# A hybrid attention and expert trunk on one core: two trunk slots instead of three, and the first sets' loads among the last trunk blocks

## The chip, the cores and the metric

The kernel runs on one core of one Trainium2 chip. The metric is the device time of one execution in microseconds.

## The reference

Two layers over 256 tokens of width 1024, all in float32. Each adds to x the output of three token mixers behind one input projection, and then a mixture of 32 experts of which each token takes two:

```python
for l in range(DEPTH):                                   # 2
    h = rmsnorm(x, attn_norm_g[l])
    z = h @ w_in[l]                                      # 1024 x 6408
    ... = split_cols(z, IN_SIZES)
    o_a = dsa_mixer(...); o_b = mla_mixer(...); o_c = chunk_band_mixer(...)
    g = sigmoid(gl)
    mix = g[0]*(o_a @ w_proj_a[l]) + g[1]*(o_b @ w_proj_b[l]) + g[2]*(o_c @ w_proj_c[l])
    x = x + mix @ w_out[l]
    x = x + hier_moe(rmsnorm(x, ffn_norm_g[l]), w_group[l], b_group[l], w_router[l], b_router[l],
                     w_gate[l], w_up[l], w_down[l])      # 32 experts, 1024 -> 256 -> 1024
return rmsnorm(x, final_norm_g)
```

## The kernel before

All weights come from HBM once, 2 MB at a time, into `ring`, six slots of 128 x 4096 floats, and into four more places of that size, `extra0` to `extra3`, that lie over tensors whose use is over.

**Trunk.** Per layer 18 blocks (`NT`): 0 to 3 the token-wise columns (512, 512, 388, 388 wide), 4 to 6 the queries, keys and values of mixer c, 7 to 12 the gates, 13 to 15 the projections, 16 and 17 the output matrix. Block i lies in slot i % 3 (`WAYS` = 3). It is used in two halves, n = 2i and 2i+1, of 24 products over two token tiles. For each half ScalarE makes the high part (`high_part`, line 1339, into `w_hi`, which lies in slot 4), GpSimd the low part (`low_part`, line 697, into `w_lo`, slot 5), and TensorE multiplies hi x hi, lo x hi and hi x lo (line 750 is the helper of all its products). `w_hi` and `w_lo` hold two halves each, even and odd n. The high part of half n waits until TensorE is through with half n-2; the semaphore `hi_made` counts high parts, `lo_made` low parts, `half_ps` the halves that TensorE is through with. A slot is free when the low part of the second half of its block is made.

**Experts.** Eight sets of four experts, in the order 0, 7, 1, 2, ..., 6; each has 8 MB of gate and up weights in four places (a slot or an extra each) and 4 MB of down weights (slots 4 and 5). Sets 0, 1, 3, 5 use ring slots 0 to 3, sets 7, 2, 4, 6 the extras. A set of `BY_CHUNKS` (0, 6, 7) is laid out by chunks of its rows, so that a quarter of its products needs one place only. Per set TensorE gathers the token rows (`gather`), multiplies with gate and up weights in quarters (`gate_up`), turns the hidden rows (`turn_hidden`), multiplies with the down weights (`down_of`: four experts in four column groups of 32, so each step is four products) and adds back (`combine`). The down weights of set 7, the last in time, come in halves into slots 1 and 2 (`down_last`).

**Queues.** SP issues nearly all transfers, in program order, and stands at a wait with all that is behind it. In the trunk, block i waits for `lo_made` of block i-3 (line 595). Behind block 5 goes one place of set 1 into slot 3 (`HELD_SLOT`, line 599). After block 17 follows `held_set()` in the order of `FIRST_SET`: extra0, extra3, extra1, slot 0, extra2, slots 1 and 2, then hT, slots 4 and 5, the two pieces named junk (keysT, zkv) and yg (lines 621 to 645). Lines 672 and 670 issue the gate and up loads of the later sets, 677 their downs, 656 and 662 the last downs. GpSimd's queue has the routing bias (`rbias`, line 692, the first transfer), the latent up-projections (`wup`, line 713) and the relative bias (`cbias`, line 714). SP's slot waits of the next layer's blocks 0, 1, 2 are for the last set that used the slot.

Of the kernel before, what the change touches and what calls it, by code (L numbers as in the profile page):

```python
# [27 lines left out]
P = 128  # L28
L = 2
# [37 lines left out]
B_CQ, B_CK, B_CV, B_GL, B_PROJ, B_WO = 4, 5, 6, 7, 13, 16  # L67
PROJ_ORDER = "cba"
HALVES = 2 * NT
WAYS = 3  # L70
HELD_SLOT = 3
HELD_BEHIND = 5

# [2 lines left out]

EXTRA = 4

FIRST_SET = ["extra0", "extra3", "extra1", 0, "extra2", 1, 2, "hT", 4, 5, "junk", "yg"]
GU_SLOT = [0, 1, 2, 3]  # L80
D_SLOT = [4, 4, 5, 5]
LAST_D_SLOT = [1, 2]
# [44 lines left out]
def build(nc, a):  # L127
    ctx = ExitStack()
    with ctx:
# [158 lines left out]
        def keys(qt):  # L288
# [16 lines left out]
        SLOT_LOADS = [TRUNK_IN_SLOT[s] + len(IN_RING) - (s == 3) + 2 * (s == LAST_D_SLOT[0]) if s < 4 else NG - 1  # L305
                      for s in range(RING)]
        slot_in = [sig(f"slot_in{s}", SLOT_LOADS[s], 16) for s in range(RING)]
        pieces_in = sig("pieces_in", 4, 16)
# [230 lines left out]
        def _(sp):  # L539
# [29 lines left out]
            for l in range(L):  # L569
# [6 lines left out]

                    return t.rearrange("p (e n) -> p e n", e=XG)

                for i in range(0 if l else 1, NT):
                    s = i % WAYS  # L580
                    if i >= WAYS:
                        sp.wait_ge(lo_made, at(lo_made, l, 2 * (i - WAYS) + 2))
                    elif l:
                        if s == LAST_D_SLOT[0]:
                            sp.wait_ge(down_half, at(down_half, l - 1))
                        elif s == LAST_D_SLOT[1]:
                            sp.wait_ge(down_ps, at(down_ps, l - 1))
                        else:
                            sp.wait_ge(gu_ps, at(gu_ps, l - 1, used_up(IN_RING[-1], s)))
                    n = KC * width(i) if i < B_PROJ else BLK  # L590
                    if i == 0:
                        sp.dma_start(ring[:, s, 0:c], stream[l * PER_LAYER, :, 0:c]).then_inc(first_in, 16)
                        sp.dma_start(ring[:, s, c:n], stream[l * PER_LAYER, :, c:n]).then_inc(slot_in[s], 16)
                        continue
                    sp.dma_start(ring[:, s, 0:n], stream[l * PER_LAYER + i, :, 0:n]).then_inc(slot_in[s], 16)
                    if i == HELD_BEHIND:
                        if l:
                            sp.wait_ge(gu_ps, at(gu_ps, l - 1, used_up(IN_RING[-1], HELD_SLOT)))
                        sp.dma_start(slot(HELD_SLOT), stream[l * PER_LAYER + NT + PER_SET + HELD_SLOT]).then_inc(slot_in[HELD_SLOT], 16)

                def down_pair(g, b, half):

                    i = g * PER_SET + (l * PER_LAYER + NT + XG + b)
                    pair = stream[bass.ds(i, 1)].rearrange("b p (c n) -> p (b c) n", c=4)
                    return pair[:, :, half * 512:(half + 1) * 512]

                def held_set():

                    for s in FIRST_SET:
                        if s in ("extra0", "extra1", "extra2", "extra3"):  # L610
                            n = int(s[-1])
                            if n == 0:
                                sp.wait_ge(half_ps, at(half_ps, l, 2 * B_PROJ))
                                sp.wait_ge(score_ps, at(score_ps, l))
                            elif n == 1:
                                sp.wait_ge(o_lo_made, at(o_lo_made, l))
                            elif n == 2:
                                sp.wait_ge(half_ps, at(half_ps, l, 2 * B_WO))
                            else:
                                sp.wait_ge(proj_used, at(proj_used, l, 8))  # L620
                            sp.dma_start(room_of(extra[n][:]), piece_of_set(NG - 1, n)).then_inc(extra_in[n], 16)
                            continue
                        if s == "hT":
                            sp.wait_ge(half_ps, at(half_ps, l))
                            sp.dma_start(hTf.rearrange("p (e n) -> p e n", e=2),
                                         piece_of_set(0, 3)[:, 0:2, :]).then_inc(pieces_in, 16)
                            continue
                        if s == "junk":
                            sp.wait_ge(sums_act, at(sums_act, l))
                            for k, place in enumerate((kf, zf)):  # L630
                                sp.dma_start(place, piece_of_set(0, 3)[:, 3, k * 512:(k + 1) * 512]).then_inc(pieces_in, 16)
                            continue
                        if s == "yg":
# [3 lines left out]
                        if s >= 4:  # L637
                            sp.wait_ge(half_ps, at(half_ps, l))
                        else:
                            i = NT - 1 - (NT - 1 - s) % WAYS  # L640
                            sp.wait_ge(lo_made, at(lo_made, l, 2 * i + 2))
                        if s < 3:
                            sp.dma_start(room_of(ring[:, s, :]), piece_of_set(0, s)).then_inc(slot_in[s], 16)
                        else:
                            sp.dma_start(slot(s), stream[l * PER_LAYER + NT + s]).then_inc(slot_in[s], 16)

                def one_set(g, first, last):
                    if first:
                        held_set()
                        return  # L650
                    if last:
                        to = LAST_D_SLOT[0]
# [36 lines left out]
        def _(pool):  # L689
            pool.memset(st[:, 40:44], -0.5).then_inc(pool_const, 1)  # L690
            pool.wait_ge(pool_const, at(pool_const, 0, 1))
            pool.dma_start(rbias[:], a["rbias"].rearrange("l n -> (l n)").partition_broadcast(P)
                           .rearrange("p (l n) -> p l n", l=L)).then_inc(rbias_in, 16)
            def low_part(l, n):

                pool.wait_ge(hi_made, at(hi_made, l, n + 1))
# [10 lines left out]
            for l in range(L):  # L707
# [40 lines left out]
        def _(pe):  # L748
# [226 lines left out]
            def down_of(l, g):  # L975

                pe.wait_ge(hidT_sb, at(hidT_sb, l, turn_of(g) + 1))
                if g:
                    pe.wait_ge(yg_sb, at(yg_sb, l, 2 * g))
                for pair in range(2):  # L980
                    pe.wait_ge(slot_in[4 + pair], at(slot_in[4 + pair], l, g + 1))
                w = [slot(4 + pair).rearrange("p (e f n) -> p e f n", e=2, f=2) for pair in range(2)]
                for half in range(2):
                    for f in range(2):
                        for j in range(XG):
                            ins = mm(ps[j * SLOTS:(j + 1) * SLOTS, 4 + half, :], hidT[:, f, j * SLOTS:(j + 1) * SLOTS],
                                     w[j // 2][:, j % 2, f, half * 512:(half + 1) * 512], f == 0, f == 1)
                    ins.then_inc(down_ps if half else down_half, 1)

            def down_last(l, g, half):  # L990

# [1113 lines left out]
```

## Time and profile before

| | us |
|---|---|
| median of 3 runs | 925.83 (923.83 to 926.45) |
| the profiled execution | 924.72 |
| its span, first to last instruction | 922.9 |
| TensorE busy | 818.6 (89%) |
| GpSimd, VectorE, ScalarE busy | 341.8, 345.1, 288.1 |
| mean rate of the DMA engines | 306 GB/s |
| mean granted TensorE clock | 0.959 |

Times in the profile are us from the start of the span. A chain row gives start, length and what the chain ran through; a window row the busy time of each engine in it, then the granted clock, the DMA share and the rate.

### The profile page before, as it was taken

To read this page: it belongs to the slowest core of one execution; us is meant where nothing else is said; L and a number is where in the kernel's file an instruction comes from. 1 tells how busy PE (TensorE), PEld (TensorE's weight loads), DVE (VectorE), ACT (ScalarE), POOL (GpSimd) and SP (SyncE) were. 2 spreads that over 40 slices of the span, in tenths; PEclk is the share of its full clock that TensorE was granted. 3 is DMA by queue.
4 is the path that set the end of the run, shared out by engine and by line. 5 is a ranking of instruction groups with operands and counts; after the bars stand their busy time and mean duration, and the time that the engine had idled before them with its cause. 6 is when DMAs were issued, how large, how long until landed. Compare 5 with 4: busy or idle time off the path is not lost.

```text
span 922.9 us, 11722 instructions
## 1 busy us (share of the span) xinstructions
PE 818.6 (89%) x4882; PEld 561.7 (61%) x4882; DVE 345.1 (37%) x643; ACT 288.1 (31%) x447; POOL 341.8 (37%) x103
## 2 busy tenths in 40 slices
PE   5999999999999968677799999999999998657966
PEld 4899888788864333323279987877888543133312
DVE  2069636515142321112141994553333332121213
ACT  4353655634311000000164355555443001000002
POOL 4888455688600000000078873476873000000000
PEclk9999999999999998899899999999999999888878
DMA  9685222447999999999977622244499999999995
GB/s 341 254 347 184 92 92 92 182 153 311 410 423 428 404 430 427 427 423 413 403 304 294 238 108 92 94 180 148 178 409 418 421 429 413 425 427 428 414 413 191
DMA packets 34793, 282.86 MB, mean 306 GB/s; under 512 B 2592, under 2 KB 2976, under 8 KB 20912
## 3 DMA queue, kind: packets, MB, share of 16 engines
q1 hardware_dynamic: 33984, 277.82, 74.6%
q0 software_dynamic: 752, 4.23, 1.3%
q8 instruction: 42, 0.69, 0.3%
q14 instruction: 15, 0.12, 0.0%
HBM read 280.99 MB, written 1.05 MB: 306 GB/s over the span
## 4 chain that ended last, share of the span: by engine, by line
PE 68%; DMA 18%; DVE 4%; ACT 3%; POOL 3%; issue 2%; SPq 1%; DVEq 0%; POOLq 0%; ACTq 0%
PE ps L750 65%; DMA ring<-in_stream 14%; DMA extra<-in_stream 4%; POOL w_lo L697 3%; DVE gates L1786 1%; PE ps L1203 1%; ACT w_hi L1339 1%; DVE xn L1840 1%; DVE xn L1759 0%; ACT ps L1450 0%; ACT gates L1339 0%; SPq L672 0%; PE ps L815 0%; ACT zkv L1339 0%; PE ps L900 0%
## 5 line engine op out<-in xcount | busy, mean ns | idle before, releaser
L697 POOL TENSOR_TENSOR w_lo<-ring,w_hi 128x2048 fp32r<-128x2048 f32 (+1 forms) x72 | 324.1, 4507 | 134.5 <-ACT w_hi L1339 134.5
L1339 ACT ACTIVATE w_hi<-ring 128x2048 fp32r<-128x2048 f32 (+1 forms) x72 | 134.7, 1871 | 140.1 <-PE ps L750 132.6
L750 PE MATMUL ps<-w_hi,hT_hi 128*128 128x512 f32 (+1 forms) x352 | 116.3, 396 | 2.8 <-ACT w_hi L1339 2.8
L750 PE MATMUL ps<-w_hi,hT_lo 128*128 128x512 f32 (+1 forms) x352 | 111.3, 381 | 0.0
L750 PE MATMUL ps<-w_lo,hT_hi 128*128 128x512 f32 (+1 forms) x352 | 87.9, 381 | 0.9 <-POOL w_lo L697 0.9
L750 PE MATMUL ps<-gates,keysT 128*128 128x512 f32 x128 | 67.2, 655 | 21.5 <-issue 8.7
L1550 ACT ACTIVATE keysT<-ps 128x256 f32<-128x256 f32 x16 | 6.2, 385 | 246.6 <-PE ps L750 246.6
L1981 DVE TENSOR_TENSOR x<-x,ps 128x512 f32<-128x512 f32 x56 | 38.5, 688 | 110.0 <-PE ps L750 109.1
L713 POOL DMA_DIRECT2D wup<-in_up x2 | 1.2, 612 | 206.5 <-PE ps L750 203.8
L750 PEld LDWEIGHTS ps<-w_hi,hT_hi 128*128 128x128 f32 x352 | 66.2, 191 | 16.0 <-ACT w_hi L1339 3.2
L742 POOL DMA_DIRECT2D ring<-in_final_gain x1 | 0.6, 617 | 203.1 <-PE ps L750 203.1
L750 PEld LDWEIGHTS ps<-wup,xn 128*128 128x128 f32 x528 | 63.6, 197 | 16.0 <-issue 15.6
L750 PEld LDWEIGHTS ps<-w_lo,hT_hi 128*128 128x128 f32 x352 | 65.2, 188 | 13.1 <-POOL w_lo L697 1.8
L750 PEld LDWEIGHTS ps<-w_hi,hT_lo 128*128 128x128 f32 x352 | 65.7, 189 | 11.5 <-issue 0.5
L750 PE MATMUL ps<-ring,gates 128*32 128x512 f32 x480 | 57.8, 630 | 16.4 <-DMA ring<-in_stream 16.4
L750 PE MATMUL ps<-extra,gates 128*32 128x512 f32 x384 | 50.6, 673 | 24.3 <-DMA extra<-in_stream 24.3
L750 PE MATMUL ps<-wup,xn 128*128 128x128 f32 (+1 forms) x528 | 68.3, 288 | 1.4 <-DVE wup L1652 1.4
L750 PE MATMUL ps<-ring,zkv 128*32 128x512 f32 x448 | 53.8, 623 | 14.5 <-DMA ring<-in_stream 8.8
L750 PEld LDWEIGHTS ps<-gates,keysT 128*128 128x128 f32 x128 | 23.5, 202 | 62.6 <-issue 34.4
L1954 DVE SCALAR_TENSOR_TENSOR keysT<-keysT,ps 128x256 f32<-128x256 f32 x16 | 6.7, 422 | 135.7 <-ACT keysT L1550 135.6
L750 PEld LDWEIGHTS ps<-ring,gates 128*32 128x32 f32 x480 | 15.9, 116 | 55.1 <-issue 54.9
L750 PEld LDWEIGHTS ps<-extra,gates 128*32 128x32 f32 x384 | 12.9, 121 | 59.5 <-issue 44.7
(240 smaller groups left out, 1176.7 us busy)
## 6 DMA issues: line engine op xcount, KB each, us to landing
ring<-in_stream SPq DMA_DIRECT2D x88, 2048.0 KB, 13.4
extra<-in_stream SPq DMA_DIRECT2D x32, 2048.0 KB, 24.4
ring<-in_stream SPq DMA_DIRECT2D x8, 1024.0 KB, 19.0
ring<-in_stream SPq DMA_DIRECT2D x4, 1552.0 KB, 12.1
ring<-in_stream SPq DMA_DIRECT2D x8, 512.0 KB, 12.3
wup<-in_up POOLq DMA_DIRECT2D x2, 1280.0 KB, 12.1
hT<-in_stream SPq DMA_DIRECT2D x2, 1024.0 KB, 7.6
x<-in_x SPq DMA_DIRECT2D x2, 512.0 KB, 5.4
```

The costliest lines, as they stand in the source:

```text
L697: pool.tensor_tensor(part_of(w_lo, n), raw_half(n), part_of(w_hi, n).bitcast(F32), ALU.subtract).then_inc(lo_made, 1)
L713: pool.dma_start(wup[:], a["up"][l]).then_inc(up_in, 16)
L742: pool.dma_start(fgain, a["final_gain"].partition_broadcast(P)).then_inc(fgain_in, 16)
L750: return pe.matmul(out, lhsT, rhs, start=start, stop=stop)
L1203: ins = pe.transpose(ps[:, 4 + kt, pos * P:(pos + 1) * P], probs[:, pos, kt * P:(kt + 1) * P], ident)
L1339: return act.activation(out, in_, ACT.Copy, scale=scale)
L1550: act.activation(th, ps[:, 6 if is_last(g) else 2, 0:FE], ACT.Tanh, scale=0.5).then_inc(tanh_sb, 1)
L1786: ins = V.scalar_tensor_tensor(out, r, w, out, ALU.mult, ALU.add)
L1840: V.tensor_tensor(probs[:, :, 0:n], probs[:, :, 0:n], r, ALU.mult).then_inc(probs_sb, 1)
L1954: V.scalar_tensor_tensor(th, th, 1.0, ps[:, bank, 0:FE], ALU.add, ALU.mult).then_inc(silu_sb, 1)
L1981: V.tensor_tensor(xs, xs, ps[:, bank + half, :], ALU.add).then_inc(x_added, 1)
```

## The change

- `WAYS` is 2: trunk blocks alternate between slots 0 and 1, and block i waits for `lo_made` of block i-2. The next layer's blocks 0 and 1 wait for slots 0 and 1; block 2 is no longer loaded ahead.
- Slot 2 is not used by the trunk. Set 0's place there is loaded behind block 5, after set 1's place in slot 3.
- `held_set(places)` is called behind the trunk blocks: extra0 behind block 15, extra1 and extra3 behind block 16, the rest behind block 17. Slots 4 and 5 are loaded in halves: "high", the halves that even n used, when half 34 is through, and "rest" after half 35. So `slot_in[4]` and `slot_in[5]` count one more, and `down_of` waits for g + 2.
- The issue of the routing bias moves from the start of GpSimd's program to behind wup and cbias of layer 0, ahead of the first low part.
- Set 6's downs use `down_by_pairs`: all products of the first two experts, then all of the last two, each pair behind its own wait. Its second quarter now stands ahead of the first `combine` of set 5, and its third ahead of the second.

```diff
-WAYS = 3
+WAYS = 2
-FIRST_SET = ["extra0", "extra3", "extra1", 0, "extra2", 1, 2, "hT", 4, 5, "junk", "yg"]
+BEHIND_BLOCK = {NT - 3: ["extra0"], NT - 2: ["extra1", "extra3"], NT - 1: ["extra2", 0, 1, "high", "hT", "rest", "junk", "yg"]}
...
+                        if s == "high" or s == "rest":
+                            sp.wait_ge(half_ps, at(half_ps, l, HALVES - 1 if s == "high" else HALVES))
+                            c = slice(0, BLK // 2) if s == "high" else slice(BLK // 2, BLK)
+                            for n in range(4, 6):
+                                sp.dma_start(ring[:, n, c], stream[l * PER_LAYER + NT + n, :, c]).then_inc(slot_in[n], 16)
+                            continue
+                        i = NT - 1 - (NT - 1 - s) % WAYS
+                        sp.wait_ge(lo_made, at(lo_made, l, 2 * i + 2))
+                        sp.dma_start(room_of(ring[:, s, :]), piece_of_set(0, s)).then_inc(slot_in[s], 16)
...
                     sp.dma_start(ring[:, s, 0:n], stream[l * PER_LAYER + i, :, 0:n]).then_inc(slot_in[s], 16)
                     if i == HELD_BEHIND:
                         if l:
                             sp.wait_ge(gu_ps, at(gu_ps, l - 1, used_up(IN_RING[-1], HELD_SLOT)))
                         sp.dma_start(slot(HELD_SLOT), stream[l * PER_LAYER + NT + PER_SET + HELD_SLOT]).then_inc(slot_in[HELD_SLOT], 16)
+                        if l:
+                            sp.wait_ge(down_ps, at(down_ps, l - 1))
+                        sp.dma_start(room_of(slot(2)), piece_of_set(0, 2)).then_inc(slot_in[2], 16)
+                    held_set(BEHIND_BLOCK.get(i, ()))
...
-            pool.dma_start(rbias[:], a["rbias"].rearrange("l n -> (l n)").partition_broadcast(P)
-                           .rearrange("p (l n) -> p l n", l=L)).then_inc(rbias_in, 16)
...
                 pool.dma_start(cbias[:].rearrange("p h t -> p (h t)"), a["rel"][l]).then_inc(cb_in, 16)
+                if not l:
+                    pool.dma_start(rbias[:], a["rbias"].rearrange("l n -> (l n)").partition_broadcast(P)
+                                   .rearrange("p (l n) -> p l n", l=L)).then_inc(rbias_in, 16)
                 low_part(l, 0)
...
+            def down_by_pairs(l, g):
+
+                pe.wait_ge(hidT_sb, at(hidT_sb, l, turn_of(g) + 1))
+                pe.wait_ge(yg_sb, at(yg_sb, l, 2 * g))
+                for pair in range(2):
+                    pe.wait_ge(slot_in[4 + pair], at(slot_in[4 + pair], l, g + 2))
+                    w = slot(4 + pair).rearrange("p (e f n) -> p e f n", e=2, f=2)
+                    for half in range(2):
+                        for f in range(2):
+                            for e in range(2):
+                                j = 2 * pair + e
+                                ins = mm(ps[j * SLOTS:(j + 1) * SLOTS, 4 + half, :], hidT[:, f, j * SLOTS:(j + 1) * SLOTS],
+                                         w[:, e, f, half * 512:(half + 1) * 512], f == 0, f == 1)
+                        if pair:
+                            ins.then_inc(down_ps if half else down_half, 1)
...
                 gate_up(l, g, 0)
+                gate_up(l, g, 1)
                 combine(l, g - 1, 0, 6)
-                gate_up(l, g, 1)
+                gate_up(l, g, 2)
                 combine(l, g - 1, 1, 6)
-                gate_up(l, g, 2)
                 gate_up(l, g, 3)
                 turn_hidden(l, g)
-                down_of(l, g)
+                down_by_pairs(l, g)
```

## Rows read from the trace of the kernel before

**Rows 1.** The page, part 4: shares of the chain that ended last.

```profile
PE 68%; DMA 18%; DVE 4%; ACT 3%; POOL 3%; issue 2%; SPq 1%; DVEq 0%; POOLq 0%; ACTq 0%
```

**Rows 2.** The chain of waits, first 20 us: start us, us, what.

```profile
2.68 8.40 DMA ring<-in_stream
...
14.46 4.61 POOL w_lo L697
```

**Rows 3.** The chain of waits in layer 0's expert stage; that issue's two landings.

```profile
314.48 0.33 SPq L677
...
DMA to landing us min/median/max: 8.0/10.7/13.4
```

**Rows 4.** Windows: us, each engine's busy time, clock, DMA share, GB/s; layer 0's expert stage.

```profile
215.00:255.00 40.00, 40.00 (x200) 33.39 (x199) 13.99 (x23) 16.25 (x20) 27.59 (x7) 1.00 1.01 404
255.00:315.00 60.00, 55.68 (x448) 30.86 (x447) 21.08 (x69) 7.07 (x16) 0.56 (x1) 0.97 1.01 424
315.00:320.00 5.00, 4.08 (x12) 1.51 (x16) 2.14 (x4) 0.08 (x1) 0.00 (x0) 1.00 0.91 344
```

**Rows 5.** Windows of 1 us at the start of the kernel.

```profile
4.00:5.00 1.00, 0.00 (x0) 0.00 (x0) 0.00 (x0) 0.00 (x0) 0.00 (x0) 1.00 2.01 155
5.00:6.00 1.00, 0.49 (x3) 0.53 (x4) 0.00 (x0) 0.61 (x2) 0.00 (x0) 1.00 0.10 4
```

**Rows 6.** Groups by line of GpSimd, 0 to 60 us: busy us, mean ns.

```profile
L692 POOL DMA_DIRECT2D rbias<-in_rbias x1 | 0.7, 701 | 0.4 <-POOL st L690 0.4
```

**Rows 7.** SP's loads into ring, 60 to 203 us; last line: the same, 505 to 665.

```profile
L595 SPq DMA_DIRECT2D ring<-in_stream x10: 327/328/328, 61.9 to 202.5; - x10
...
DMA to landing us min/median/max: 7.6/7.7/8.0
...
DMA to landing us min/median/max: 7.5/7.7/9.0
```

**Rows 8.** Timeline of GpSimd, 39 to 57 us, and of ScalarE: start us, us, instruction.

```profile
39.92 7.13 POOL L697 TENSOR_TENSOR w_lo<-ring,w_hi 128x1552 fp32r<-128x1552 f32 x2 [2.51 <-ACT w_hi L1339]
48.73 8.17 POOL L697 TENSOR_TENSOR w_lo<-ring,w_hi 128x1552 fp32r<-128x1552 f32 x2 [1.68 <-ACT w_hi L1339]
...
50.27 1.92 ACT L1339 ACTIVATE w_hi<-ring 128x2048 fp32r<-128x2048 f32 x1 [1.62 <-PE ps L750]
...
72.67 1.92 ACT L1339 ACTIVATE w_hi<-ring 128x2048 fp32r<-128x2048 f32 x1 [3.36 <-PE ps L750]
```

**Rows 9.** Timeline of TensorE, half 8: the first low products.

```profile
56.95 1.22 PE L750 MATMUL ps<-hT_hi,w_lo 128*128 128x256 f32 x8 [0.24 <-POOL w_lo L697]
```

**Rows 10.** Timeline of ScalarE and GpSimd, halves 34 and 35 of layer 0.

```profile
235.72 1.92 ACT L1339 ACTIVATE w_hi<-ring 128x2048 fp32r<-128x2048 f32 x1 [2.14 <-PE ps L750]
241.16 1.92 ACT L1339 ACTIVATE w_hi<-ring 128x2048 fp32r<-128x2048 f32 x1 [3.52 <-PE ps L750]
...
237.71 4.61 POOL L697 TENSOR_TENSOR w_lo<-ring,w_hi 128x2048 fp32r<-128x2048 f32 x1 [1.73 <-ACT w_hi L1339]
```

**Rows 11.** Timeline of SP, 205 to 258 us; landing of yg's piece, issued at 257.4.

```profile
213.65 6.12 SPq L621 DMA_DIRECT2D extra<-in_stream  x3
...
236.01 12.14 SPq L643 DMA_DIRECT2D ring<-in_stream  x2
...
DMA to landing us min/median/max: 15.5/15.5/15.5
```

**Rows 12.** Timeline of TensorE, end of layer 1, and the landing of set 6's downs.

```profile
888.23 3.64 PE L750 MATMUL ps<-extra,gates 128*32 128x512 f32 x16 [3.17 <-DMA extra<-in_stream]
...
898.10 5.02 PE L750 MATMUL ps<-ring,zkv 128*32 128x512 f32 x32 [4.06 <-DMA ring<-in_stream]
...
903.83 3.70 PE L750 MATMUL ps<-gates,keysT 128*128 128x512 f32 x8 [0.34 <-ACT gates L1339]
907.46 3.64 PE L750 MATMUL ps<-ring,hT 128*32 128x512 f32 x32
...
DMA to landing us min/median/max: 18.2/20.5/22.8
```

More of the change, by code:

```diff
@@ L304, in build @@
         cb_in = sig("cb_in", 1, 16)
-        SLOT_LOADS = [TRUNK_IN_SLOT[s] + len(IN_RING) - (s == 3) + 2 * (s == LAST_D_SLOT[0]) if s < 4 else NG - 1
+        SLOT_LOADS = [TRUNK_IN_SLOT[s] + len(IN_RING) - (s == 3) + 2 * (s == LAST_D_SLOT[0]) if s < 4 else NG
                       for s in range(RING)]
@@ L577, in room_of, with held_set @@
                     return t.rearrange("p (e n) -> p e n", e=XG)
[L579 to L609, printed above, removed]
+                def held_set(places):
+                    for s in places:
                         if s in ("extra0", "extra1", "extra2", "extra3"):
@@ L636, in held_set @@
                             continue
-                        if s >= 4:
-                            sp.wait_ge(half_ps, at(half_ps, l))
-                        else:
[L640 to L645, printed above, removed]
+                        if s == "high" or s == "rest":
[4 more added lines that the diff above has]
+                            continue
@@ new lines, in held_set @@
+                        i = NT - 1 - (NT - 1 - s) % WAYS
+                        sp.wait_ge(lo_made, at(lo_made, l, 2 * i + 2))
+                        sp.dma_start(room_of(ring[:, s, :]), piece_of_set(0, s)).then_inc(slot_in[s], 16)
+                for i in range(0 if l else 1, NT):
+                    s = i % WAYS
+                    if i >= WAYS:
+                        sp.wait_ge(lo_made, at(lo_made, l, 2 * (i - WAYS) + 2))
+                    elif l:
+                        if s == LAST_D_SLOT[0]:
+                            sp.wait_ge(down_half, at(down_half, l - 1))
+                        else:
+                            sp.wait_ge(gu_ps, at(gu_ps, l - 1, used_up(IN_RING[-1], s)))
+                    n = KC * width(i) if i < B_PROJ else BLK
+                    if i == 0:
+                        sp.dma_start(ring[:, s, 0:c], stream[l * PER_LAYER, :, 0:c]).then_inc(first_in, 16)
+                        sp.dma_start(ring[:, s, c:n], stream[l * PER_LAYER, :, c:n]).then_inc(slot_in[s], 16)
+                        continue
+                    sp.dma_start(ring[:, s, 0:n], stream[l * PER_LAYER + i, :, 0:n]).then_inc(slot_in[s], 16)
+                    if i == HELD_BEHIND:
+                        if l:
+                            sp.wait_ge(gu_ps, at(gu_ps, l - 1, used_up(IN_RING[-1], HELD_SLOT)))
+                        sp.dma_start(slot(HELD_SLOT), stream[l * PER_LAYER + NT + PER_SET + HELD_SLOT]).then_inc(slot_in[HELD_SLOT], 16)
+                        if l:
+                            sp.wait_ge(down_ps, at(down_ps, l - 1))
+                        sp.dma_start(room_of(slot(2)), piece_of_set(0, 2)).then_inc(slot_in[2], 16)
+                    held_set(BEHIND_BLOCK.get(i, ()))
@@ L647, in one_set, with down_pair @@
+                def down_pair(g, b, half):
+                    i = g * PER_SET + (l * PER_LAYER + NT + XG + b)
+                    pair = stream[bass.ds(i, 1)].rearrange("b p (c n) -> p (b c) n", c=4)
+                    return pair[:, :, half * 512:(half + 1) * 512]
                 def one_set(g, first, last):
                     if first:
-                        held_set()
                         return
@@ L980, in down_of @@
                 for pair in range(2):
-                    pe.wait_ge(slot_in[4 + pair], at(slot_in[4 + pair], l, g + 1))
+                    pe.wait_ge(slot_in[4 + pair], at(slot_in[4 + pair], l, g + 2))
                 w = [slot(4 + pair).rearrange("p (e f n) -> p e f n", e=2, f=2) for pair in range(2)]
@@ L988, in down_of @@
                     ins.then_inc(down_ps if half else down_half, 1)
+            def down_by_pairs(l, g):
+                pe.wait_ge(hidT_sb, at(hidT_sb, l, turn_of(g) + 1))
+                pe.wait_ge(yg_sb, at(yg_sb, l, 2 * g))
+                for pair in range(2):
+                    pe.wait_ge(slot_in[4 + pair], at(slot_in[4 + pair], l, g + 2))
+                    w = slot(4 + pair).rearrange("p (e f n) -> p e f n", e=2, f=2)
[7 more added lines that the diff above has]
+                            ins.then_inc(down_ps if half else down_half, 1)
             def down_last(l, g, half):
```

## The prediction

> **What bounds the kernel now.** I read the page first: TensorE carries 68% of the chain that ended last and DMA 18%, so two limits alternate [rows 1]. The chain in order of time says where. The start waits for a DMA of 8.40 us, then for GpSimd's first low part (14.46 to 19.07) [rows 2], and from then on the trunk runs on TensorE. The expert stage goes on in TensorE until the SP issue at 314.48 and is DMA afterwards [rows 3]; layer 1 repeats this. The windows explain it: the transfers are saturated from 215 us on (404 GB/s), yet at 315 to 320 they drop to 344 GB/s, because SP stood at the wait for set 1's down products and the queue ran empty [rows 4]. So in each layer the stream becomes the bound only from an issue that TensorE's own path releases. The reader is to keep this in mind: bytes moved ahead of that issue buy nothing by themselves.
>
> The sum is made against the profiled execution, 924.72 us (span 922.9 plus 1.8 around it). The median of the runs is 925.83, 1.1 more; I carry the difference over.
>
> **Routing bias.** Before the change it is the first transfer of GpSimd's queue. Its packets run from about 4 us: in that microsecond the engines are more than fully busy at 155 GB/s, in the next they move 4 GB/s, while the first weight half, issued at 2.68, is still queued [rows 5]. Against some 425 GB/s [rows 4] that is (425-155+425-4)/425 = 1.6 us of lost transfer, directly in front of the DMA that heads the chain. Without it the first half should land 1.6 us sooner. Bounds: 0 (start-up of x's transfers, not the bias) to -2.0; I take **-1.6**. Moved, its issue costs GpSimd 0.70 us [rows 6] behind wup and cbias and ahead of the first low part, which TensorE waits for until 19.1 [rows 2]: **+0.7** (0.6 to 0.8), in layer 0 alone. Its packets then go last in GpSimd's queue, under block 2, which has room, as the next part shows. The reader of the bias is the routing at about 250 us.
>
> **Ring of two in the early trunk.** Block i is now issued when the low part of block i-2 is made. A lone 2 MB block lands 7.6 to 8.0 us after issue, 7.7 in the middle (10 loads) [rows 7]. The 388-wide blocks 2 and 3 take the issue times that 3 and 4 have now, and their high parts start some 8 us after them, so they land in time (block 3 with little to spare, 0.5 us in layer 0 and none in layer 1). Block 4 doesn't: it would be issued at the end of the low part of half 5, 39.92 + 3.58 = 43.5, and land at 51.3. Its high part starts at 50.27 now and the low part at 48.73 + 3.57 = 52.3, directly behind it [rows 8]. TensorE already waits 0.24 us for that low part, until 56.95 [rows 9]. So the 1.0 us by which the block is late goes through: **+1.0 in each layer** (0.8 to 1.2). Behind block 5 now go two held pieces of 2 MB. Block 5 lands at 60.0, the pieces at 4.95 us each (2.1 MB at 424 GB/s [rows 4]) at 69.9, block 6 at 74.9, while its high part starts at 72.67 now [rows 8] and at 73.7 with the delay already there. A high part is made 3.5 us before TensorE takes it up and the low part 1.2 us after that (half 34 shows the pattern [rows 10]); a half of 24 products lasts 241.16 - 235.72 = 5.4 us, 0.23 each, and this block's halves have 16 of them ahead of the low ones, 3.6 us, so 2.4 us of room. Late by 1.2: nothing (up to +0.5). From block 7 to 15 the gap from issue to need is 9.5 us and more.
>
> The Trainium skill, page DMA: Bandwidth & Descriptors, section Anatomy of one DMA, gives, for GpSimd's path, 2.0 us plus bytes over 436 GB/s, which an estimate makes 6.8 us for such a block. With that, block 4 would land at 50.3 and the +1.0 would vanish. The loads here don't agree: 7.6 us is the shortest of ten [rows 7]. The result that it would give is a rival below.
>
> **End of the trunk.** The pieces of sets 0 and 7 go between blocks 15, 16 and 17. Block 15 is issued at 202.5 [rows 7] instead of block 16, and nothing is ahead of it: lands 210.3. Behind it queue extra0, block 16 (213.2), extra1, extra3 and block 17 (224.1), at 404 GB/s 5.2 us each [rows 4]. SP's new waits ahead of block 17 (extra1's for the low part of the last output, extra3's for the eighth product used) end by 219.8, where the third of the issues that begin at 213.65 is done now [rows 11], so SP is at block 17 in time. But its data come fifth behind block 15's: extra0 215.5, block 16 220.9, then 226.1, 231.3, 236.5. The high part of half 34 starts at 235.72 now and its low part is made at 242.3 [rows 10]; TensorE starts half 34 at 241.16, where ScalarE is released for half 35, and needs the low part after 8 products, 1.8 us later, at 243.0. Late by 0.9 against a room of 0.7: **+0.2 per layer** (0 to 1.3).
>
> What does the interleaving give back? From 236.5: extra2 241.7, slot 0 246.9. Then the queue is empty, because slot 1 is free only at 247.8: it lands 255.5, and with the four halves of slots 4 and 5, hT, keysT, zkv and yg (15.6 us at 5.2 us per 2 MB) the last piece is there at 271.1. Now it lands at 257.4 + 15.5 = 272.9 [rows 11]. A lead of 1.8 us. TensorE doesn't wait for that piece, and the lead shrinks again before the stream becomes the bound: the issue at 314.48 is TensorE's, and its first transfer lands 8.0 us later now [rows 3], where 7.7 is the least to expect. The lead beyond that only makes the hole before it longer. **-0.3 per layer** (0 to -0.7).
>
> **Set 6.** Layer 1: its down weights, issued at 874.8 and 875.2, land 18.2 and 22.8 us later, pair 0 at 893.0 and pair 1 at 898.0. Now all 32 instructions start after pair 1, at 898.10, and take 5.02 us; the same 32 take 3.64 where TensorE was busy just before [rows 12]. The difference, 1.4 us, is the clock after the idle time: the last quarter before it took 3.64 us for 16 instructions, as long as 32 take elsewhere, so 1.2 GHz in place of 2.4. By pairs, half of the work goes ahead. But it is no half: four products of a step use four column groups of 32 at once, two use two. Eight instructions take 3.64/4 = 0.91 us; a 128-column one of the same 512 columns takes 3.70/8 = 0.46 alone [rows 12], so two behind each other on one group already take 0.91. I therefore price a step of a pair like a full step: pair 0 costs 3.64 and, being first after the idle time, 1.4 more, that is 5.0; pair 1 then costs 3.64. Layer 1: pair 0 can start at 893.1 if the hidden rows are there, else at 894.5, where they are now; it ends at 898.1 to 899.5, pair 1 at 901.7 to 903.1, against 903.1 now: 0 to -1.3, taken **-0.6**. The second combine moved behind the third quarter fills some of the idle time before the last quarter, which ran at the low level; so the hidden rows may come sooner. Layer 0 has the same wait of some 5 us between the hidden rows and pair 1, and its last quarter ran less slowly, so that more of it can be used: **-1.0** (+0.3 to -1.4). That the clock gets no better for pair 0's work gives the bound on the other side, +0.8 in each.
>
> The Trainium skill, page TensorE: Matmul & The Clock Gate, part 3 on packing small matmuls, has tiles run concurrently with a span of one matmul plus about 4 ns per tile. By that a step of two is as long as one of four, as the rows of single products suggest; it speaks against splitting by pairs, and the rival below prices it.
>
> **Sum.** Layer 0: -1.6 + 0.7 + 1.0 + 0.2 - 0.3 - 1.0 = -1.0. Layer 1: 1.0 + 0.2 - 0.3 - 0.6 = +0.3. Together -0.7: 924.0 profiled, **925.1** for the median.
>
> **Rivals.**
> (a) The stream bounds the whole expert stage, and the lead of 1.8 us per layer is kept: 2 x (1.8 - 0.3) less, 922.1. For it: 404 to 424 GB/s from 215 us on. Against: the drop at 315 [rows 4].
> (b) Slower: lone blocks land after 9.0 us, not 7.7, when every second one is awaited so closely. In layer 1 one of eleven took 9.0 [rows 7]. Block 4 and block 17 are each 1.3 later in each layer, and there is no room left for either: 4 x 1.3 = 5.2 more, 930.3. It decides from about 8.7 us on. Against it stand the ten loads [rows 7].
> (c) Pair 0 delays pair 1 at the low clock: +0.8 in place of -1.0 and -0.6, so 3.2 more, 928.3.
> (d) The bias held nothing up: 925.1 + 1.6 = 926.7. For it: x's own transfers start slowly.
> (e) Blocks land 0.9 us sooner than the rows have it: no late block 4, 2 x 0.9 less, and no +0.2: 922.9.
> That the change doesn't do what it says is not likely here: the order of issues is written out, and the waits follow.
>
> **How the numbers follow.** Forecast 0.50, (a) 0.13, (b) 0.08, (c) 0.12, (d) 0.12, (e) 0.05. A measurement can tell about 0.3%, 2.8 us, from no change. Faster by more than that (under 923.1): (a), (e) and 0.05 of the forecast's own spread, 0.23. Slower (over 928.6): (b) and a little of (c), 0.11. The same: 0.66. The range takes in (a) and (c) with some of the bounds and leaves out (b): 921.5 to 928.7.
>
> **What would show it.** Right: the first high part near 9.5 us in place of 11.1; a wait for DMA ahead of the high part of half 8 in both layers, and TensorE waiting 1.2 us for its low part; an issue of set 2's downs within 1 us of 314.5; a fresh drop of GB/s just before it; and pair 0's 16 instructions taking over 3.5 us. Wrong: a transfer rate without a gap from 215 to 450 us and an earlier issue (then (a)); waits for blocks 16, 17 or 6 of over 1 us ((b)); set 6's downs ending later than before ((c)).

## The result, and the profile after

The changed kernel takes **928.65 us** (median, 924.83 to 931.41), the kernel before beside it 925.81 (923.83 to 928.92): a ratio of 1.0027 [1.0018, 1.0037], 2.8 us slower. The forecast was 925.1, that is 0.7 faster; the change is slower instead, and clear of noise, though the time lies inside the stated range, at its upper end. The profiled execution took 929.68 us (span 927.9), 4.96 more than the one before. It is 1.0 above its kernel's median, the one before 1.1 below its own, and without that 2.8 is left.

**The start.** The chain of waits of the changed kernel (start us, us, what), for [rows 2]:

```profile
2.67 7.40 DMA ring<-in_stream
...
13.54 0.53 POOL rbias L715
...
14.09 4.59 POOL w_lo L696
```

The first weight half lands 1.0 sooner, the bias's issue (0.53, and 0.1 more in the issue of wup) now stands ahead of the low part, and that begins 0.37 sooner in all. The windows, for [rows 4, 5] (us, five engines' busy time, clock, DMA share, GB/s):

```profile
4.00:5.00 1.00, 0.00 (x0) 0.00 (x0) 0.00 (x0) 0.00 (x0) 0.00 (x0) 1.00 0.99 379
5.00:6.00 1.00, 0.54 (x3) 0.57 (x4) 0.00 (x0) 0.65 (x2) 0.00 (x0) 1.00 0.92 341
...
215.00:216.00 1.00, 1.00 (x6) 0.82 (x5) 0.89 (x2) 0.00 (x0) 1.00 (x1) 1.00 0.55 188
...
215.00:255.00 40.00, 38.79 (x184) 31.66 (x183) 13.07 (x21) 14.90 (x17) 27.91 (x7) 1.00 0.89 357
...
315.00:320.00 5.00, 3.50 (x21) 0.99 (x13) 1.38 (x2) 0.97 (x2) 0.00 (x0) 1.00 0.94 349
```

At 4 to 6 us most of the lost transfer is back (379 and 341 GB/s, where 155 and 4 were). From 215 to 255 the stream moves less than before (357 against 404 GB/s), and TensorE is no longer busy all of the time (38.79 of 40).

**High parts that a block's landing released.** ScalarE's timeline, the rows whose releaser is a DMA behind the first blocks, for [rows 8, 10] (layer 0's halves 8, 12 and 34; layer 1's halves 6, 8, 12 and 34). In brackets stands how long the engine was idle before the row, and what ended that:

```profile
50.74 1.92 ACT L1357 ACTIVATE w_hi<-ring 128x2048 fp32r<-128x2048 f32 x1 [2.54 <-DMA ring<-in_stream]
...
75.45 1.92 ACT L1357 ACTIVATE w_hi<-ring 128x2048 fp32r<-128x2048 f32 x1 [5.73 <-DMA ring<-in_stream]
...
237.93 1.92 ACT L1357 ACTIVATE w_hi<-ring 128x2048 fp32r<-128x2048 f32 x1 [3.90 <-DMA ring<-in_stream]
...
495.99 1.50 ACT L1357 ACTIVATE w_hi<-ring 128x1552 fp32r<-128x1552 f32 x1 [2.48 <-DMA ring<-in_stream]
...
504.89 1.92 ACT L1357 ACTIVATE w_hi<-ring 128x2048 fp32r<-128x2048 f32 x1 [2.58 <-DMA ring<-in_stream]
...
530.02 1.91 ACT L1357 ACTIVATE w_hi<-ring 128x2048 fp32r<-128x2048 f32 x1 [6.13 <-DMA ring<-in_stream]
...
692.39 1.92 ACT L1357 ACTIVATE w_hi<-ring 128x2048 fp32r<-128x2048 f32 x1 [3.75 <-DMA ring<-in_stream]
```

Before, none of these seven waited for a DMA. What TensorE loses by them (its timeline, the low products of halves 8 and 34 of layer 0, and of half 34 of layer 1), for [rows 9]:

```profile
57.38 1.22 PE L752 MATMUL ps<-hT_hi,w_lo 128*128 128x256 f32 x8 [1.10 <-POOL w_lo L696]
...
244.57 1.19 PE L752 MATMUL ps<-w_lo,mix_hi 128*128 128x512 f32 x4 [1.21 <-POOL w_lo L696]
...
248.33 0.60 PE L817 MATMUL ps<-cst,x 128*128 128x128 f32 x4
...
699.02 1.20 PE L752 MATMUL ps<-w_lo,mix_hi 128*128 128x512 f32 x4 [1.06 <-POOL w_lo L696]
```

The row at 248.33 is the first of the products that turn x behind the trunk. In the kernel before it began at 246.34, so layer 0's trunk ends 2.0 us later: -0.4 from the start, +0.9 at half 8, nothing at half 12, **+1.5 at half 34**. In layer 1 the same comparison (702.78 against 697.74, that is 5.0, of which 2.3 was there at the layer's start) adds nothing at half 6, 0.95 at half 8, 0.45 at half 12 and **1.3 at half 34**. There the high part starts 1.6 later than the delay already there would have it; TensorE loses less, since it had some room.

**SP's queue ahead of half 34**, for [rows 11] (layer 0's timeline; the last three rows are the landings of block 16, extra1 and block 17 behind their issues at 213.61, 214.93 and 224.50):

```profile
213.61 0.33 SPq L633 DMA_DIRECT2D ring<-in_stream  x1
214.93 4.69 SPq L593 DMA_DIRECT2D extra<-in_stream  x2
224.50 0.34 SPq L633 DMA_DIRECT2D ring<-in_stream  x1
...
DMA to landing us min/median/max: 9.2/9.2/9.2
...
DMA to landing us min/median/max: 13.0/13.0/13.0
...
DMA to landing us min/median/max: 13.4/13.4/13.4
```

So block 16 lands at 222.8, extra1 at 227.9, block 17 at 237.9. Extra0, issued at 203.37, landed at 215.8. Between it and block 16 lie 7.0 us, not one transfer's 5.1. The window from 215 to 216 above, at 188 GB/s, shows a part of that hole.

**Set 2's downs**, for [rows 3]: SP's timeline and the landing in either layer.

```profile
316.49 0.80 SPq L678 DMA_DIRECT2D ring<-in_stream  x2
...
770.86 0.80 SPq L678 DMA_DIRECT2D ring<-in_stream  x2
...
DMA to landing us min/median/max: 9.6/9.6/9.6
...
DMA to landing us min/median/max: 9.8/9.8/9.8
```

The issue is 2.0 later in layer 0, as the trunk's end is, and its landing 1.6 more. In layer 1 it is 5.2 later, and its landing 1.8 more. **Set 6**, for [rows 12], TensorE's timeline in both layers:

```profile
446.04 8.51 PE L752 MATMUL ps<-ring,zkv 128*32 128x512 f32 x32 [1.13 <-DMA ring<-in_stream]
...
894.53 1.92 PE L752 MATMUL ps<-extra,gates 128*32 128x512 f32 x16 [1.26 <-DMA extra<-in_stream]
...
899.53 8.44 PE L752 MATMUL ps<-ring,zkv 128*32 128x512 f32 x32 [1.15 <-DMA ring<-in_stream]
```

The rows of 8.51 and 8.44 us hold both pairs. Pair 1 landed at 450.9 and 904.3 and the downs end 3.6 us behind it in both; before, it was 5.2 and 5.1. The last quarter of layer 1 takes 1.92 us in place of 3.64.

### The profile page after: what moved, and what is told of

It reads as the page before. It is cut to its first block, busy times and chain, and to the rows that moved or that the text cites. A ratio compares the mean times of both kernels' runs of the same rounds, so it can differ in the third digit from the quotient of the medians.

```text
span 927.9 us, 11725 instructions
## 1 busy us (share of the span) xinstructions
PE 825.7 (89%) x4882; PEld 562.4 (61%) x4882; DVE 334.3 (36%) x643; ACT 287.6 (31%) x447; POOL 341.2 (37%) x103
## 4 chain that ended last, share of the span: by engine, by line
PE 61%; DMA 20%; POOL 6%; ACT 5%; DVE 5%; issue 2%; SPq 1%; DVEq 0%; POOLq 0%; ACTq 0%
PE ps L752 59%; DMA ring<-in_stream 11%; DMA extra<-in_stream 9%; POOL w_lo L696 6%; ACT w_hi L1357 2%; DVE gates L1804 1%; PE ps L1221 1%; DVE xn L1858 1%; ACT gates L1357 0%; DVE xn L1777 0%; ACT ps L1468 0%; DVE x L1999 0%; ACT zkv L1357 0%; PE ps L817 0%; PE ps L1106 0%
## 5 line engine op out<-in xcount | busy, mean ns | idle before, releaser
L752 PE MATMUL ps<-gates,keysT 128*128 128x512 f32 x128 | 69.3, 673 | 21.7 <-issue 9.0
L752 PE MATMUL ps<-ring,gates 128*32 128x512 f32 x480 | 60.2, 651 | 16.6 <-DMA ring<-in_stream 16.6
L752 PEld LDWEIGHTS ps<-w_hi,hT_lo 128*128 128x128 f32 x352 | 65.8, 189 | 11.5 <-issue 0.5
L752 PE MATMUL ps<-extra,gates 128*32 128x512 f32 x384 | 46.7, 630 | 23.7 <-DMA extra<-in_stream 23.7
L752 PE MATMUL ps<-ring,zkv 128*32 128x512 f32 x448 | 60.6, 611 | 8.0 <-ACT zkv L1357 5.7
## 6 DMA issues: line engine op xcount, KB each, us to landing
extra<-in_stream SPq DMA_DIRECT2D x32, 2048.0 KB, 24.3
hT<-in_stream SPq DMA_DIRECT2D x2, 1024.0 KB, 10.1
```

What stands on the lines that cost most here:

```text
L752: return pe.matmul(out, lhsT, rhs, start=start, stop=stop)
```

## The experiments

The first four ran together, beside a kernel before of 926.9.

**1. The routing bias alone.** The kernel before with

```diff
-            pool.dma_start(rbias[:], a["rbias"].rearrange("l n -> (l n)").partition_broadcast(P)
-                           .rearrange("p (l n) -> p l n", l=L)).then_inc(rbias_in, 16)
...
                 pool.dma_start(cbias[:].rearrange("p h t -> p (h t)"), a["rel"][l]).then_inc(cb_in, 16)
+                if not l:
+                    pool.dma_start(rbias[:], a["rbias"].rearrange("l n -> (l n)").partition_broadcast(P)
+                                   .rearrange("p (l n) -> p l n", l=L)).then_inc(rbias_in, 16)
                 low_part(l, 0)
```

> The kernel before with the routing bias moved behind wup and cbias, nothing else. Theory A (trunk blocks arrive late and cost the time; bias and set 6 gain): the first high part starts at 10.1 us as in the changed kernel, the move costs GpSimd 0.6 us ahead of the first low part, so 0.4 to 0.5 us less in all, ratio 0.9995. Theory B (the bias held nothing up in front of the first weights): first high part at 11.1 us as before, and 0.6 us more.

Measured: 926.0, ratio 0.9996 [0.9984, 1.0008]. Its chain has the first weights at 7.46 us after 2.68, and

```profile
14.15 4.59 POOL w_lo L695
```

so the low part starts 0.3 sooner. The two effects of the move nearly cancel.

**2. The ring alone.** The changed kernel with the bias at the start again, and set 6's order and downs as before.

> The changed kernel with the bias at its old place and set 6 as before: two slots, slot 2's piece behind block 5, the pieces among blocks 15 to 17 and the halves of slots 4 and 5 are left. Theory A: half 8 waits for block 4 (0.9 us in each layer), half 34 for block 17 (1.5 us in each), half 12 of layer 1 for block 6 (0.4), together 5.3 us more than before, ratio 1.0057, and the issue of set 2's downs 2.4 us later in layer 0 than before. Theory C (the trunk's delay is partly hidden by the stream, and it is the stream that lost 1.5 us at each of two or three landings): the trunk's part counts less, ratio under 1.004, and late landings in the expert stage with no late issue.

Measured: 933.05, ratio 1.0073 [1.0039, 1.0106]. ScalarE's row of half 34 in layer 0, and the landing of set 2's first down piece:

```profile
238.27 1.92 ACT L1356 ACTIVATE w_hi<-ring 128x2048 fp32r<-128x2048 f32 x1 [3.33 <-DMA ring<-in_stream]
...
DMA to landing us min/median/max: 11.4/11.4/11.4
```

The whole loss is in the ring and its interleaved loads. It is 6.8 us by the ratio, where 5.3 were expected, which the interval still holds; this trace is of an execution of 936.32, 3.3 above the median, and the late landings in it (11.4, and 11.5 in layer 1) are looked at in experiments 9 and 10.

**3. Set 6 alone.** The kernel before with `down_by_pairs` and the new order of the two combines.

> The kernel before with set 6 by pairs and its combines one quarter later, nothing else. Theory A: the downs end 3.6 us after pair 1 lands instead of 5.2, in each layer, 3 us less in all, ratio 0.9968. Theory C: the same at this place, but the stream ahead of it decides where it stands. Rival (the two pairs cost more on TensorE than they hide): no gain, ratio 1.000.

Measured: 921.97, ratio 0.9957 [0.9945, 0.9969]. TensorE's timeline in layer 0:

```profile
445.82 3.63 PE L750 MATMUL ps<-ring,zkv 128*32 128x512 f32 x16 [1.14 <-DMA ring<-in_stream]
450.62 3.63 PE L750 MATMUL ps<-ring,zkv 128*32 128x512 f32 x16 [1.18 <-DMA ring<-in_stream]
```

Pair 0 is through before pair 1 lands. The three parts add up: -0.04% - 0.43% + 0.73% is +0.26%, and the whole change has +0.27%. So close a match is luck, as the ring's part alone is known to 0.33% only.

**4. Block 17 ahead of the two extras.** The changed kernel with

```diff
-BEHIND_BLOCK = {NT - 3: ["extra0"], NT - 2: ["extra1", "extra3"], NT - 1: ["extra2", 0, 1, "high", "hT", "rest", "junk", "yg"]}
+BEHIND_BLOCK = {NT - 3: ["extra0"], NT - 2: [], NT - 1: ["extra1", "extra3", "extra2", 0, 1, "high", "hT", "rest", "junk", "yg"]}
```

> The changed kernel with extra1 and extra3 issued behind block 17 instead of ahead of it. Theory A: block 17 lands 7.7 to 9 us after its issue, 232 to 233.5 us, ahead of its high part, so half 34 waits for nothing and 1.2 to 1.6 us of each layer come back: 2.4 to 3.2 us less than the changed kernel, so ratio to the kernel before 0.9995. Theory C: the trunk ends sooner, but the pieces come later by as much, and the time stays within 1 us of the changed kernel's, ratio 1.002 to 1.003.

Measured: 924.93, ratio 0.9982 [0.9973, 0.9991]. ScalarE's half 34, and TensorE's first low products of it:

```profile
236.17 1.92 ACT L1357 ACTIVATE w_hi<-ring 128x2048 fp32r<-128x2048 f32 x1 [2.18 <-PE ps L752]
...
243.16 1.07 PE L752 MATMUL ps<-w_lo,mix_hi 128*128 128x512 f32 x4
```

In both layers no DMA releases half 34 any more, and TensorE takes the low products 1.4 us sooner than in the changed kernel (244.57). By the medians 3.7 us come back, by the two ratios 4.2. Of these 2.8 are the two halves 34 (1.5 and 1.3). The rest isn't assigned: set 2's downs landed after 7.7 and 7.8 us here, which experiments 9 and 10 look at, while TensorE waited for the last piece of the held set (experiments 11 and 12).

**5. Only by pairs, combines as before.** The next four ran together, beside a kernel before of 926.27.

> The kernel before with set 6's downs by pairs; the order of combines and quarters is as before. Theory (the second pair's landing sets the end, and only 16 instructions are left behind it): the downs end 3.6 us after pair 1's landing in both layers where all 32 took 5.0 to 5.2, so 1.5 us per layer, and the time is 3.0 below the kernel before. Rival (the filled idle time of the moved combine made the gain): pair 0 starts at a lower clock and holds pair 1 up, the end comes 4.3 or more after the landing, and at most 1.5 us are gained in all.

Measured: 922.2, ratio 0.9957 [0.9944, 0.9971], the whole gain of experiment 3. Both gain 4.0 us by the ratio, more than the 3.1 that the two profiles give. TensorE in layer 1, where the hidden rows came later than pair 0 had landed:

```profile
895.00 7.12 PE L750 MATMUL ps<-ring,zkv 128*32 128x512 f32 x32 [0.47 <-ACT zkv L1355]
```

The pairs run back to back in 7.12 us and end at 902.1, again 3.6 after pair 1's landing at 898.45.

**6. Only the order.** Quarters 1 and 2 of set 6 ahead of the combines, downs as before.

> The kernel before with only the second and third quarter of set 6 moved ahead of the two combines; its downs still wait for both pairs. Theory: the last quarter takes less than 3.64 us in layer 1 and the hidden rows come sooner, but the downs start at pair 1's landing as before and their 32 instructions take 5.0 us, since the idle time ahead of them is not shorter: no change of the time, within 0.3 us. Rival (the clock is better where less time is idle before it): the 32 take 4.3 or less, 0.7 us or more gained per layer.

Measured: 925.78, ratio 0.9993 [0.9979, 1.0007]. TensorE in layer 0 and the last quarter of layer 1:

```profile
449.72 5.07 PE L750 MATMUL ps<-ring,zkv 128*32 128x512 f32 x32 [6.23 <-DMA ring<-in_stream]
...
892.98 3.58 PE L750 MATMUL ps<-extra,gates 128*32 128x512 f32 x16 [2.76 <-DMA extra<-in_stream]
```

The downs take 5.07 as before, and 5.47 in layer 1. The last quarter takes 3.58, hardly less than the 3.64 of before, though the order is that of the changed kernel, where it took 1.92 behind a shorter wait.

**7. One transfer less ahead of block 17.** The changed kernel with extra3 alone behind it.

> The changed kernel with extra3's piece behind block 17 in place of ahead of it: one transfer of 2 MB less in front of block 17. Theory (a threshold: block 17 is needed at some 236 and came at 237.9): it lands near 232.8, the high part of half 34 is released by TensorE at 236.2 as in the run with both pieces behind block 17, and the time is that run's, about 924.9. Rival (every piece ahead costs in proportion): half of the 3.7 us come back, 926.8.

Measured: 925.6, ratio 0.9993 [0.9974, 1.0011], between the two theories' times and too wide to choose. The profile chooses: half 34 in layer 0, and the landing of block 17, issued at 224.48:

```profile
236.18 1.92 ACT L1357 ACTIVATE w_hi<-ring 128x2048 fp32r<-128x2048 f32 x1 [2.18 <-PE ps L752]
...
DMA to landing us min/median/max: 10.2/10.2/10.2
```

It lands at 234.7, not at the 232.8 expected, and still 1.5 ahead of its need: the start is that of experiment 4 to 0.01 us. A block that is early by 1.5 costs nothing here, one that is late by 1.75 costs 1.5.

**8. Three slots for blocks 0 to 5, two behind them.** Experiment 4's kernel with

```diff
+WAY = [i % 3 if i < 6 else i % 2 for i in range(NT)]
...
-                    s = i % WAYS
-                    if i >= WAYS:
-                        sp.wait_ge(lo_made, at(lo_made, l, 2 * (i - WAYS) + 2))
+                    s = WAY[i]
+                    before = [b for b in BLOCKS_OF[s] if b < i]
+                    if before:
+                        sp.wait_ge(lo_made, at(lo_made, l, 2 * before[-1] + 2))
```

and set 0's place in slot 2 loaded behind block 8.

> The changed kernel with both pieces behind block 17 and with three slots for blocks 0 to 5, two from block 6 on; slot 2's piece goes behind block 8 in place of 5. Theory (the late blocks 4 and 6 cost 0.9 us in each layer and 0.45 in layer 1, and nothing swallows that later): no high part is released by a DMA after the first ones, half 16 starts 0.9 sooner in layer 0, and the time is 2.2 below the run with only the two pieces moved: 922.7. Rival (the stream's issues or another wait take it back): 924.5 or more.

Measured: 922.55, ratio 0.9960 [0.9945, 0.9975], where 922.7 was expected. Half 8 in both layers:

```profile
49.87 1.92 ACT L1362 ACTIVATE w_hi<-ring 128x2048 fp32r<-128x2048 f32 x1 [1.63 <-PE ps L757]
...
500.04 1.92 ACT L1362 ACTIVATE w_hi<-ring 128x2048 fp32r<-128x2048 f32 x1 [1.63 <-PE ps L757]
```

Blocks 4 and 6 cost what the rows said, 2.3 us over both layers: the medians differ by 2.4, the ratios by 2.0.

**9 and 10. Both kernels once more**, for set 2's landing.

> The changed kernel once more, for the landing of set 2's first down piece, which came 9.6 and 9.8 us after its issue in the two layers where the kernel before has 8.0 twice. Theory (it belongs to the kernel: the late block 17 shifts the state in which the queue meets that issue): 9.5 or more in both layers again. Rival (it differs from execution to execution, as it did in four of the runs without a late block): 7.6 to 8.1 in at least one layer, and a span shorter by as much.

> The kernel before once more, for the same landing. Theory (it belongs to the kernel): 8.0 in both layers again. Rival (it differs from execution to execution): either; seven of eight landings that I have of unchanged set 6 kernels without a late block are below 8.2 or above 9.8, none between, so a value of 9.8 or more would show the kernel before in the other state, with a span of 924.5 or more.

Measured: 928.99, ratio 1.0028 [0.9985, 1.0071], and 927.92, ratio 1.0015 [0.9991, 1.0038] (the kernel before against itself, so this much is its scatter). Half 34 of the changed kernel waits for its DMA again in both layers; the last row is the landing of set 2's first down piece in layer 1 (9.6 in layer 0):

```profile
238.06 1.92 ACT L1357 ACTIVATE w_hi<-ring 128x2048 fp32r<-128x2048 f32 x1 [3.91 <-DMA ring<-in_stream]
...
692.49 1.92 ACT L1357 ACTIVATE w_hi<-ring 128x2048 fp32r<-128x2048 f32 x1 [4.34 <-DMA ring<-in_stream]
...
DMA to landing us min/median/max: 8.6/8.6/8.6
```

And the same landing of the kernel before, layer 0 and layer 1:

```profile
DMA to landing us min/median/max: 9.8/9.8/9.8
...
DMA to landing us min/median/max: 7.6/7.6/7.6
```

The stall at block 17 belongs to the change; the landing of set 2's downs differs from execution to execution of one kernel. That the changed kernel has the long landing more often isn't excluded: of its six (experiment 2 counted in) five were 9.6 or more, of the four of the kernel before one. A late block isn't needed for it: with three slots and no late block experiments 3, 5 and 6 had 10.2, 9.9 and 10.1 in layer 0.

**11 and 12. The better versions.** The last two ran together, beside a kernel before of 927.11. The kernel before (three slots) with set 6's part and the bias behind the first two low parts; and experiment 8's kernel with the bias there too.

```diff
                 low_part(l, 0)
                 low_part(l, 1)
+                if not l:
+                    pool.dma_start(rbias[:], a["rbias"].rearrange("l n -> (l n)").partition_broadcast(P)
+                                   .rearrange("p (l n) -> p l n", l=L)).then_inc(rbias_in, 16)
```

> The kernel before with the two parts that helped: set 6's order and its downs by pairs, and the routing bias, here behind the first two low parts of layer 0. Theory (the bias costs the start twice, by its packets ahead of the first weights and by its issue ahead of the first low part): the first low part starts near 13.6 in place of 14.46, and the time is 0.9 below the run with set 6's part alone (921.97): 921.1. Rival (the later start of a low part is swallowed by TensorE's own path): 922.0. With three slots no high part waits for a block of the trunk.

> The run with three slots up to block 5 and two after, with the routing bias behind the first two low parts. Theory: the first low part starts 0.55 sooner than in that run (14.14) and the time follows, 922.0. If early loads among the last trunk blocks were worth anything beyond that, this kernel would be below the one with three slots throughout; I expect it not to be, since set 2's downs are issued by TensorE's path in both.

Measured: **920.77**, ratio 0.9937 [0.9918, 0.9955], and 922.07, ratio 0.9949 [0.9930, 0.9968]. GpSimd's timeline in the first:

```profile
13.34 9.14 POOL L695 TENSOR_TENSOR w_lo<-ring,w_hi 128x2048 fp32r<-128x2048 f32 x2
```

Behind the low parts the bias costs the start nothing: 1.1 us sooner than before (14.46). The version with three slots throughout beats both kernels, and the early loads add nothing to it. The trace of experiment 12 shows a place where it loses. TensorE, at the first products that need yg's piece, the last one of the held set:

```profile
272.54 0.62 PE L757 MATMUL ps<-hT,gates 128*32 128x512 f32 x2 [1.31 <-DMA gates<-in_stream]
...
722.78 0.62 PE L757 MATMUL ps<-hT,gates 128*32 128x512 f32 x2 [1.38 <-DMA gates<-in_stream]
```

The piece lands at 272.5 and 722.8. With three slots it is there at 271.5 and 721.0 and TensorE waits for it in neither layer. The same wait stands in experiment 4 (0.42 and 1.66) and in experiment 8 (0.17 and 0.50). In these three kernels the piece takes 16.0 to 16.4 us from its issue, in those with three slots 15.0 to 15.7, and even there TensorE waits now and then (0.62 in experiment 1, 0.85 in experiment 6, each in one layer). In the kernel before the piece lands at 272.9, 0.35 ahead of its use at 273.25.

## Why the prediction was wrong

The sum had -0.7, and the medians have +2.8. The step that failed most clearly is the term for block 17.

**What bounds the kernel: right.** Bytes moved ahead of set 2's issue bought nothing. The issue moved by what TensorE's trunk did, +2.0 against +2.0 in layer 0 and +5.2 against +5.0 in layer 1. "TensorE doesn't wait for that piece" held for the changed kernel; in the kernel before it held by 0.35 us in layer 0 and by 0.1 in layer 1; in experiments 4, 8 and 12, with early loads and a trunk that ends sooner than the changed kernel's, TensorE does wait.

**The routing bias: right in kind, too large.** Taken -1.6 + 0.7; measured -1.0 + 0.6. The two windows lost 1.6 us of transfer; with the bias moved they still lose 0.3 against the same 425 GB/s. Where the other 0.3 went isn't shown. Experiments 1 and 11 show both halves of the term, and with the first weights 0.9 and 1.2 sooner rival (d) fell.

**Block 4: right.** +1.0 per layer forecast, +0.9 and +0.95 measured, with the wait of 1.1 us at the low part that was named. The load took 7.6 us from its issue. The Trainium skill, page DMA: Bandwidth & Descriptors, section Anatomy of one DMA, has 6.8 by an estimate for such a block on GpSimd's path. By that the wait would not be there; the measurement on SP's queue decides against it, and rival (e) fell with it. **Block 3** was late by 0.5 in layer 1, where "in time" stood; it cost TensorE nothing. **Block 6**: nothing in layer 0, +0.45 in layer 1, inside the bound given.

**Block 17: here the forecast fell.** The step was "block 16 220.9, then 226.1, 231.3, 236.5", late by 0.9 against a room of 0.7, "+0.2 per layer". Measured: +1.5 and +1.3. The mechanism was right, and two sizes in it were not.

The first is the time from block 16's issue to block 17's landing. The forecast has 213.2 + 7.7 for block 16, a lone load's time, and three transfers of 5.2 behind it, 23.3 us. It was 24.3 in layer 0: block 16 took 9.2, and the three behind it 5.1, 5.1 and 4.9. In layer 1 it was 24.1: block 16 took 7.7, but extra1 came 6.4 behind it. (The issue itself was 0.4 later in layer 0, and so was the need.) The 9.2 could have been seen in part: in layer 0 the load issued near 213 took 8.6 to 9.4 in every kernel, 8.9 in the kernel before for its own block 17, but the rows that gave the 7.7 end at 203.

The second is the room. In the kernel before the low part of half 34 is made at 242.32 and taken here:

```profile
242.71 1.07 PE L750 MATMUL ps<-w_lo,mix_hi 128*128 128x512 f32 x4
```

That is 0.4, not 0.7, and experiment 4 has the same (242.8 and 243.16). Block 17 came at 237.9, 1.75 after its need at 236.2, and 1.75 - 0.4 is 1.35 of the 1.4 that TensorE's low products come later. So 0.2 + 1.0 + 0.3 is the 1.5 of layer 0, and 0.2 + 0.8 + 0.3 the 1.3 of layer 1. Layer 0's lies outside the range given for this term (0 to 1.3). Rival (b) named this place, but with lone loads of 9.0 us at both blocks; block 4's took 7.6.

**The stream's lead: wrong in sign in the profiled execution.** -0.3 per layer was taken from the issue-to-landing time, 8.0 before and 7.7 at least. The profiled landings were 9.6 and 9.8, and in the kernel before they vary from 7.6 to 9.8; whether the change has a part in it stays open. The held set's last piece came 1.2 sooner only.

**Set 6: right in kind, too small.** -1.0 and -0.6 forecast, -1.6 and -1.5 measured. That a pair's step costs what a full one does holds: 16 steps of two take 7.12 where 8 of four take 3.64 [rows 12]. The Trainium skill, page TensorE: Matmul & The Clock Gate, part 3, gives the same by its rule for packed tiles. Rival (c), that pair 0 delays pair 1, fell all the same: the landings lie 4.9 us apart. Pair 0 takes 3.63 at the high clock, and where it starts at the low one it just fits. The windows of the changed kernel have the granted clock at 0.53, the 1.2 GHz level, under pair 0 of layer 0, and at 1.00 under pair 1:

```profile
446.00:449.60 3.60, 3.56 (x10) 0.98 (x12) 0.00 (x0) 0.00 (x0) 0.00 (x0) 0.53 0.95 374
450.90:454.40 3.50, 3.50 (x18) 0.84 (x16) 0.00 (x0) 0.60 (x1) 0.00 (x0) 1.00 1.05 387
```

So in these runs pair 1 meets a TensorE that has just worked: 3.6 us. Without pairs the 32 products behind the idle wait took 5.0 and 5.1 in the profile before, but 5.4 to 6.4 in experiments 1 and 10, so the gain may well be larger in most executions than in the profiled ones; that would fit the 4.0 of experiments 3 and 5 and isn't shown. The moved combines did nothing (experiment 6); the sum needs no term for them.

**The balance.** Layer 0 of the profiled execution: -0.4 + 0.9 + 1.5 - 1.6 is +0.4, and 1.6 of late landing makes 2.0; measured 2.3 at its end. In layer 1 the terms are +0.95 + 0.45 + 1.3 - 1.5, that is +1.2, and 1.8 of late landing makes 3.0; measured 2.7 (5.0 in all). There the landing of set 2's downs is 7.0 later than before and pair 1's of set 6 only 6.3, so 0.7 of the lateness was absorbed on the way. By the medians the trunk's terms are +4.7 and set 6 is -4.0, that is +0.7 of the 2.8 measured; 2.1 stay open, and the late landing is only a candidate for them. With block 17 on time the kernel is within 0.3% of the one before: experiment 4 is that kernel. The gain of set 6 is real and was spent in the trunk.

## What to carry to other kernels

A ring that is one slot shorter moves every issue one use later: check each block from its issue to its need, take the time of the load nearest in place and layer, and doubt a room that is smaller than the scatter of such loads (7.5 to 9.4 us here, and once 9.6). Keep optional transfers out of the way of the last block that someone waits for: a block that is early by 1.5 us costs nothing, one that is late by 1.75 costs nearly all of it. But then look at who waits for the last of the optional ones. Where a consumer waits for two landings with idle time ahead, work on the first can be worth doing even at double cost. Here it fitted between two landings 4.9 us apart, and the rest ran at a granted clock of 1.00.

## What was not expected of the hardware

- One and the same issue (set 2's downs, some 3 us before the queue runs empty) landed after 7.6 to 8.6 us or after 9.6 to 11.5, and in the kernel before once after 8.0 and once after 9.8, in the same layer. What decides it stays open; no run here separates it.
- The 2 MB loads issued at 212 to 215 us in layer 0 took 8.6 to 9.4 us in all kernels, the same ones in layer 1 7.6 to 8.6, and once 9.6 (experiment 9). The cause wasn't tried.
- The same quarter of set 6 in the same order took 1.92 us behind a wait of 1.26, at a granted clock of 1.00 (the changed kernel), and 3.58 behind one of 2.76, at 0.52 (experiment 6).
